# Strassen's seven block products for a float32 gate and up projection, and a new placement of the modulation columns

### Which function is being tuned?

```python
h = _rmsnorm(x, g_ffn) * (1.0 + sc2) + sh2           # 512 x 1024
x = x + gt2 * ((silu(h @ w_gate) * (h @ w_up)) @ w_down)   # w_gate, w_up: 1024 x 2816, w_down: 2816 x 1024
mod = silu(c) @ w_ada + b_ada                         # six vectors of 1024 for the first block
mod_2 = silu(c_2) @ ada_w_2[i] + ada_b_2[i]           # and for each layer of the second; also for c_ctx_2
```

### Which lines change?

Each 1024 x 256 tile of w_gate and w_up is seen as 2 x 2 blocks (halves of the 1024 inputs by halves of the 256 features), and h as 2 x 2 blocks (halves of the inputs by halves of the tokens). Strassen's scheme, in Winograd's form, computes the four result blocks by seven block products instead of eight: VectorE forms four sums of weight blocks for each tile and, once, four sums of blocks of h; TensorE runs seven products of four matmuls with 256 columns; ScalarE copies the first product out of PSUM, and VectorE combines the seven in seven operations. The silu and the product with the up half then run on SBUF, for two chunks at once. The modulation tiles are spread anew: 8 beside the second attention, 4 beside the merge, 3 beside the output projection, 9 beside gate and up, 24 beside the down product.

```diff
     left = list(range(len(SIDE)))
-    for stage, tiles, each in (("qk", 4, 1), ("va", 2, 1), ("cq", 3, 1), ("ckv", 1, 1), ("kr", 1, 1),
-                               ("ukv", 1, 1), ("uq", 4, 1), ("wo", 4, 1), ("ffn", 22, 2)):
-        for t in range(tiles):
+    for stage, tiles, each in (("qk", range(4), 1), ("va", range(2), 1), ("cq", range(3), 1), ("ckv", range(1), 1),
+                               ("kr", range(1), 1), ("ukv", range(1), 1), ("uq", range(4), 1), ("ga", range(8), 1),
+                               ("up", range(2), 2), ("wo", range(3), 1), ("ffn", range(4, 22, 2), 1), ("down", range(8), 3)):
+        for t in tiles:
...
-            r.add(("ffn", 2 * t + k))
+            r.add(("ffn", 2 * t + k)); b.add(("ffn", 2 * t + k), 4)
             side("ffn", 2 * t + k)
-        b.add(("ffn", t), 4)
...
+        WSUM = [wv(19456 - 2048 * k, 4, 4 * P).rearrange("p s (k n) -> p s k n", k=4) for k in range(2)]
+        HSUM = wv(13312, 4, 4 * C).rearrange("p s (k n) -> p s k n", k=4)
+        UTMP = wv(21504, 2, C)
+        P1SB = inv[:, C:2 * C]
...
+            pool.wait_ge(S["act_ready"], FC // 2)
...
-                for j in range(2):
-                    if t:
-                        act.wait_ge(*me.read(("ffn", t - 1), 2 + j))
-                    act.wait_ge(*me.full(("ffn", t), j))
-                    b = me.bank(("ffn", t), j)
-                    act.activation(SG[:, j, :], b[:, :], ACT.Silu).then_inc(me.freed(("ffn", t), j), 1)
+                for u in (2 * t, 2 * t + 1):
+                    if u:
+                        act.wait_ge(*me.read(("ffn", u - 1), 2))
+                    act.wait_ge(*me.full(("ffn", u), 0))
+                    act.activation(P1SB, me.bank(("ffn", u), 0)[:, 0:C], ACT.Copy).then_inc(S["p1_ready"], 1)
+                act.wait_ge(*me.read(("ffn", 2 * t), 3))
+                act.activation(SG[:, 0:2, :], SG[:, 0:2, :], ACT.Silu).then_inc(S["silu_ready"], 1)
...
+            def weight_sums(u):
+
+                dve.wait_ge(*me.landed(("ffn", u)))
+                w = me.slot(("ffn", u))[:, 0:DC * 256].rearrange("p (k n) -> p k n", k=DC)
+                a11, a12, a21, a22 = w[:, 0:4, 0:P], w[:, 4:8, 0:P], w[:, 0:4, P:2 * P], w[:, 4:8, P:2 * P]
+                s1, s2, s3, s4 = (WSUM[u % 2][:, k] for k in range(4))
+                v.tensor_tensor(s1, a21, a22, ALU.add).then_inc(me.stepped(), 1)
+                v.tensor_tensor(s3, a11, a21, ALU.subtract).then_inc(me.stepped(), 1)
+                dve.wait_ge(*me.steps())
+                v.tensor_tensor(s2, s1, a11, ALU.subtract).then_inc(me.stepped(), 1)
+                dve.wait_ge(*me.steps())
+                v.tensor_tensor(s4, a12, s2, ALU.subtract).then_inc(S["wsum_ready"], 1)
+
+            def token_sums():
+
+                dve.wait_ge(*me.next("h_ready", 2 * DC))
+                b11, b12, b21, b22 = (HT[:, 4 * k:4 * k + 4, C * n:C * n + C] for k in range(2) for n in range(2))
+                t1, t2, t3, t4 = (HSUM[:, k] for k in range(4))
+                v.tensor_tensor(t1, b12, b11, ALU.subtract).then_inc(S["hsum_ready"], 1)
+                v.tensor_tensor(t3, b22, b12, ALU.subtract).then_inc(S["hsum_ready"], 1)
+                dve.wait_ge(S["hsum_ready"], 1)
+                v.tensor_tensor(t2, b22, t1, ALU.subtract).then_inc(S["hsum_ready"], 1)
+                dve.wait_ge(S["hsum_ready"], 3)
+                v.tensor_tensor(t4, t2, b21, ALU.subtract).then_inc(S["hsum_ready"], 1)
+
+            def gather_products(u):
+
+                st = ("ffn", u)
+                b = [me.bank(st, k) for k in range(4)]
+                p1, p2, p3, p5, p7, p6, p4 = (b[k // 2][:, C * (k % 2):C * (k % 2) + C] for k in range(7))
+                u2, u4 = UTMP[:, 0, :], UTMP[:, 1, :]
+                top, low = SG[:, u % 2 * 2, :], SG[:, u % 2 * 2 + 1, :]
+                if u:
+                    dve.wait_ge(*me.steps())
+                    dve.wait_ge(*me.read(("ffn", u - 1), 1))
+                    dve.wait_ge(*me.read(("ffn", u - 1), 3))
+                if u > 1:
+                    dve.wait_ge(S["act_ready"], u // 2)
+                dve.wait_ge(*me.full(st, 0))
+                dve.wait_ge(*me.next("p1_ready"))
+                v.tensor_tensor(top[:, 0:C], P1SB, p2, ALU.add).then_inc(me.freed(st, 0), 1)
+                dve.wait_ge(*me.full(st, 1))
+                dve.wait_ge(*me.full(st, 2))
+                v.tensor_tensor(u2, P1SB, p6, ALU.add).then_inc(me.stepped(), 1)
+                dve.wait_ge(*me.steps())
+                v.tensor_tensor(u4, u2, p5, ALU.add).then_inc(me.stepped(), 1)
+                dve.wait_ge(*me.steps())
+                v.tensor_tensor(u2, u2, p7, ALU.add).then_inc(me.freed(st, 2), 1)
+                v.tensor_tensor(top[:, C:T], u4, p3, ALU.add).then_inc(me.stepped(), 1)
+                dve.wait_ge(*me.read(st, 2))
+                v.tensor_tensor(low[:, C:T], u2, p5, ALU.add).then_inc(me.freed(st, 1), 1)
+                dve.wait_ge(*me.full(st, 3))
+                v.tensor_tensor(low[:, 0:C], u2, p4, ALU.subtract).then_inc(me.freed(st, 3), 1)
+
             for t in range(4):
+                if t == 3:
+                    weight_sums(0)
                 for j in range(2):
                     add_back(("wo", t), j, 2 * t + j, mod1[:, 2, :], "x")
                 side("wo", t)
             norm(("n2", T, DC, x1, lambda c: acol[:, 1, c:c + 1], h1, "scaled"))
+            token_sums()
+            weight_sums(1)
             xc = lambda c: XC[:, c, T:A]
             hc = lambda c: HT[:, c, T:A]
             for t in range(FC // 2):
-                side("ffn", 2 * t)
-                side("ffn", 2 * t + 1)
-                for j in range(2):
-                    dve.wait_ge(*me.read(("ffn", t), j))
-                    dve.wait_ge(*me.full(("ffn", t), 2 + j))
-                    b = me.bank(("ffn", t), 2 + j)
-                    v.tensor_tensor(ACTF[:, 2 * t + j, :], b[:, :], SG[:, j, :], ALU.mult).then_inc(
-                        me.freed(("ffn", t), 2 + j), 1)
+                for u in (2 * t, 2 * t + 1):
+                    gather_products(u)
+                    if u + 2 < FC:
+                        weight_sums(u + 2)
+                    if u % 2:
+                        dve.wait_ge(*me.steps())
+                        dve.wait_ge(*me.read(("ffn", u), 3))
+                        dve.wait_ge(*me.next("silu_ready"))
+                        v.tensor_tensor(ACTF[:, 2 * t:2 * t + 2, :], SG[:, 0:2, :], SG[:, 2:4, :], ALU.mult).then_inc(
+                            S["act_ready"], 1)
+                    side("ffn", u)
                 if t == 6:
                     inverse((0, "n1c"), C)
                 if t == 7:
                     scale((0, "n1cb"), C, DC, xc, lambda c: ac2[:, 0, 1, 0, c:c + 1], hc, "scaled")
+            for t in range(FC // 2):
+                side("down", t)
...
+            def by_products(u):
+
+                st = ("ffn", u)
+                w = tile(st, DC, 256)
+                half = lambda k, n: HT[:, 4 * k:4 * k + 4, C * n:C * n + C]
+                wsum = lambda s: WSUM[u % 2][:, s - 1]
+                hsum = lambda s: HSUM[:, s - 1]
+                products = ((w[:, 0:4, 0:P], half(0, 0)), (w[:, 4:8, 0:P], half(1, 0)), (wsum(4), half(1, 1)),
+                            (wsum(1), hsum(1)), (wsum(3), hsum(3)), (wsum(2), hsum(2)), (w[:, 4:8, P:2 * P], hsum(4)))
+                for n, (lhs, rhs) in enumerate(products):
+                    if n % 2 == 0:
+                        for bank_free, count in me.free(st, n // 2):
+                            pe.wait_ge(bank_free, count)
+                    if n == 2:
+                        pe.wait_ge(*me.next("wsum_ready"))
+                    if u == 0 and n > 2:
+                        pe.wait_ge(*me.next("hsum_ready"))
+                    o = me.bank(st, n // 2)[:, C * (n % 2):C * (n % 2) + C]
+                    for k in range(4):
+                        if u == 0 and n < 2:
+                            pe.wait_ge(*me.next("h_ready"))
+                        last = mm(o, lhs[:, k, :], rhs[:, k, :], k == 0, k == 3)
+                    if n % 2 or n == 6:
+                        last.then_inc(me.fills(st, n // 2), 1)
+                spent.append((st,))
+
             for t in range(FC // 2):
-                g = tile(("ffn", 2 * t), DC, 256)
-                for j in range(2):
-                    dense((("ffn", t), j), g, P * j, P, h1, fresh="h_ready" if t + j == 0 else None)
-                spent.append((("ffn", 2 * t),))
-                u = tile(("ffn", 2 * t + 1), DC, 256)
-                for j in range(2):
-                    dense((("ffn", t), 2 + j), u, P * j, P, h1)
-                spent.append((("ffn", 2 * t + 1),))
+                by_products(2 * t)
+                by_products(2 * t + 1)
...
-                w = tile("down", 2, D, t)
+                w = tile(("down", t), 2, D)
+                pe.wait_ge(*me.next("act_ready"))
```

(31 more changed lines are left out.)

### What does the profiler show before the change?

How to read it: one execution, slowest core, us unless ns; L and a number is a source line. 1 busy time by engine, 2 the same in 40 slices (tenths; PEclk the granted TensorE clock), 3 DMA queues, 4 the chain that set the end, 5 groups by cost and what they waited for, 6 DMA issues and landing times.

```text
span 2803.2 us, 30624 instructions
## 1 busy us (share of the span) xinstructions
PE 2659.7 (95%) x12572; PEld 1246.5 (44%) x12572; DVE 884.6 (32%) x1698; ACT 456.7 (16%) x958; POOL 108.0 (4%) x109
## 2 busy tenths in 40 slices
PE   7999999999999999998969999999799969999999
PEld 3543444444444445755534444444455523333333
DVE  5444432378853002264140000000225242222222
ACT  2121222010010011133121111111213321111110
POOL 1000000000000000000011111111000000000000
PEclk9999999999999999999989999999899989999999
DMA  8622312345556211110249999999511039999996
GB/s 325 236 94 94 113 45 88 106 162 227 225 225 225 75 60 60 38 61 1 77 171 403 404 403 401 398 403 404 161 61 46 30 137 380 417 409 416 417 416 253
DMA packets 156860, 607.32 MB, mean 217 GB/s; under 512 B 12592, under 2 KB 80816, under 8 KB 98352
## 3 DMA queue, kind: packets, MB, share of 16 engines
q1 hardware_dynamic: 144624, 574.52, 52.4%
q0 software_dynamic: 10704, 27.89, 3.4%
q10 hardware_dynamic: 1456, 3.86, 0.4%
HBM read 594.67 MB, written 17.32 MB: 218 GB/s over the span
## 4 chain that ended last, share of the span: by engine, by line
PE 70%; issue 15%; DMA 8%; DVE 5%; ACT 2%; SPq 0%; POOL 0%; DVEq 0%; POOLq 0%; ACTq 0%
PE ps L1777 68%; DMA expert_sums_x<-W 5%; DMA ring<-in_w_in 1%; DVE stat L1306 1%; PE ps L1783 1%; DMA rev_rows<-rev_bias 1%; ACT W L877 1%; DVE W L1750 0%; PE ps L2400 0%; DVE prods L1149 0%; PE ps L2356 0%; DVE XC L1466 0%; DVE W L1635 0%; DVE W L1633 0%; DVE W L1638 0%
## 5 line engine op out<-in xcount | busy, mean ns | idle before, releaser
L1777 PE MATMUL ps<-HT,ring 128*128 128x512 f32 (+1 forms) x2128 | 864.2, 567 | 17.1 <-DMA ring<-in_w_in 6.0
L1777 PE MATMUL ps<-W 128*64 128x512 f32 (+7 forms) x3000 | 596.5, 503 | 26.4 <-ACT W L890 7.5
L1777 PEld LDWEIGHTS ps<-HT,ring 128*128 128x128 f32 x2128 | 405.8, 192 | 467.1 <-issue 451.7
L1777 PE MATMUL ps<-ring,W 128*64 128x512 f32 (+3 forms) x3168 | 467.0, 491 | 4.3 <-issue 2.6
L1777 PEld LDWEIGHTS ps<-W 128*64 128x64 f32 (+4 forms) x3000 | 238.8, 138 | 343.7 <-issue 292.5
L1777 PE MATMUL ps<-W,ring 128*128 128x512 f32 (+2 forms) x736 | 317.0, 592 | 2.4 <-DVE W L1375 1.2
L1777 PEld LDWEIGHTS ps<-ring,W 128*64 128x64 f32 (+2 forms) x3168 | 174.6, 126 | 275.9 <-issue 244.2
L1149 DVE CUSTOM_DVE_ANT_0 prods<-ring,cond,pcol 128x1024 f32<-128x1024 f32 x208 | 266.9, 1283 | 31.0 <-DMA ring<-in_w_ada_first 13.8
L1777 PEld LDWEIGHTS ps<-W,ring 128*128 128x128 f32 (+2 forms) x736 | 135.3, 184 | 183.0 <-issue 183.0
L1466 DVE SCALAR_TENSOR_TENSOR XC<-ps,mod,XC 128x512 f32<-128x512 f32 (+1 forms) x128 | 90.6, 716 | 352.6 <-PE ps L1777 318.5
L1660 DVE TENSOR_TENSOR W<-ps,W 128x512 f32<-128x512 f32 (+1 forms) x32 | 17.9, 558 | 509.9 <-PE ps L1777 509.9
(11 more groups left out here) (215 smaller groups left out, 1348.7 us busy)
## 6 DMA issues: line engine op xcount, KB each, us to landing
ring<-in_w_gate SPq DMA_DIRECT2D x139, 1024.0 KB, 9.0
ring<-in_w_up SPq DMA_DIRECT2D x75, 1024.0 KB, 11.5
W<-in_w_up SPq DMA_DIRECT2D x64, 1024.0 KB, 12.6
W<-in_w_down SPq DMA_DIRECT2D x64, 1024.0 KB, 11.6
HT<-in_w_down SPq DMA_DIRECT2D x64, 1024.0 KB, 12.1
ring<-in_ada_w SPq DMA_DIRECT2D x48, 1024.0 KB, 7.6
ring<-in_w_in SPq DMA_DIRECT2D x30, 1024.0 KB, 5.7
ring<-in_w_ada_rest SPq DMA_DIRECT2D x16, 1024.0 KB, 6.2
```

Of the source, the lines that this page charges most:

```text
L1777: ins = nc.tensor.matmul(o, l, r, start=start, stop=stop)
```

### How fast was the old version?

| | |
|---|---|
| time, median of 3 runs | 2806.1 us (2805.36 to 2807.01) |
| the profiled execution | 2805.18 us |
| its span | 2803.2 us, mean granted TensorE clock 0.984 |
| TensorE busy | 2659.7 us (95%) |
| VectorE busy | 884.6 us (32%) |
| ScalarE busy | 456.7 us (16%) |
| chain that ended last | TensorE 70%, issue 15%, DMA 8%, VectorE 5%, ScalarE 2% |
| gate and up stage | first and last silu start at 600.2 and 883.9 us |

### Did it help?

The kernel now needs 1.3% less time.

The changed kernel takes 2770.13 us (median, 2768.81 to 2771.6) against 2805.74 us, a ratio of 0.9872 with a 95% interval of 0.9855 to 0.989. The profiled execution took 2768.81 us, its span is 2767.0 us.

The account below looks back on a forecast made before the run. The prediction took TensorE to bound the kernel where the change acts, in gate and up. Its terms summed as 2806 - 33 - 2 + 2 + 1 = 2774 us, range 2764 to 2789.

Parts of the forecast that it names:

- The pace of the half-width matmuls: Gate and up: 256-column records at 218 to 226 ns each, so 26 to 38 us less, likeliest about 33.
- The first tile: Start of gate and up: half-width matmuls outrun the scaled rows, about 2 us lost again.
- the start of the down product: Where the down product begins after gate and up: 1 us lost.
- The work on VectorE: Gate and up: 6.2 us per tile, 7.5 with waits; about 20 us per 24 us pair, behind TensorE's shadow.
- The norm: Before gate and up: the modulation tile behind the last output add-back disappears, 2 us back.
- the other modulation tiles go where TensorE also has the longer work: Outside gate and up: 24 tiles, some 88 us of reductions, stand beside the down product's about 152 us; no loss counted.
- The rival: Gate and up: VectorE's chain takes 14.3 us per tile, TensorE waits, about 2817 us; chance of slower 0.05.

### Why the prediction held in size, and where its steps missed

The forecast was 2774 us, 32 us faster; measured were 2770.13 us, 35.6 us faster than 2805.74. The main cause is the one it named: TensorE bounds gate and up, and seven block products instead of eight leave an eighth of the columns out, 12.085 us per tile instead of 13.735. With an eighth product put back, which nobody reads, the kernel took 2807.09 us, 37 us more, the old time within 0.2%. With the new placement of the modulation tiles alone it took 2806.69 us, no gain at all.

**The pace of the half-width matmuls was mis-sized.** The forecast took 218 to 226 ns per record from rows after the feed-forward and came to 33 us less in gate and up. Measured: 215.8 ns, 36.3 us less over 22 tiles. The rows that it took were busy time divided by count, and the busy time of a run of records counts its last one whole, at 379 ns. The first line below is such a run of the changed kernel, the second the 96 records that the forecast took (start us, us, what):

```profile
605.67 3.62 PE L1853 MATMUL ps<-HT,ring 128*128 128x256 f32 x16
```

```profile
1177.37 20.94 PE L1777 MATMUL ps<-ring,HT 128*128 128x256 f32 x96
```

For 16 records 3.62 us are 226 ns each, though they follow each other every 215.8; for 96 in one run the tail weighs less, 218 ns. The trace before had the right pace too: the record behind the 96 starts at 1198.14, 20.77 us after their first, 216 ns each.

**The first tile lost 1.0 us more than before, not 2, and in part by the clock.** The forecast gave 2 us back there, because half-width matmuls would outrun the rows of h that the norm scales, and 1 us at the start of the down product. The step that reads the first tile's sixth product starts 13.26 us after its first matmul, where 48 records take 10.36; so 2.9 us are lost. The kernel before had lost 1.9 there already (8.75 us to the first silu, where 16 records take 6.87). In the changed kernel the first 16 records took 6.08 us instead of 3.45, at a granted clock of 0.50 from 590 to 596 us. In the kernel with the modulation tile behind the copy of the last head (told below) the clock was back at 1.00 from 590 us, the same records took 5.05 us, and they ended 0.6 us behind the last scaled row. So the rows can account for at most about 1.6 us, and the lower clock took 1.0 more. The start of the down product lost nothing more (a wait of 1.1 us against 1.2). The stage from first gate matmul to first down matmul fell from 307.26 to 271.88 us, 35.4 us, where the forecast had 30 net.

**The work on VectorE stayed in TensorE's shadow, as forecast.** The forecast had 6.2 to 7.5 us per tile for sums, combinations and the product; the timeline shows about 6.0 (four sums in 2.7 us, seven combinations in 2.7, half a product of 1.2), and 5.3 us for a modulation tile. From 660 to 700 us VectorE is busy 26.22 us of 40 and the matmuls wait for nothing. The slack is uneven: before the sixth product VectorE idles 5.25 to 5.98 us in a tile without a modulation tile, and 1.46 us in one with it. The Trainium skill ("VectorE: DVE Perf Modes", The TRN2 errata) has (N + 151) / 0.96 ns for a float32 sum of two tensors of N elements, 691 ns for 512 and 1224 for 1024; the trace has 683 to 692 and 1216 to 1226.

**The norm gave back 3.7 us, not 2.** The modulation tile that VectorE computed between the last add-back of the output projection and the norm's reciprocal went, and from the sum of squares to the first gate matmul the time fell from 10.78 to 7.09 us.

**The step that failed: "the other modulation tiles go where TensorE also has the longer work".** By this the modulation tiles moved out of gate and up would cost nothing. It counts work and not order. Beside the second attention, the tile of the last head stood ahead of the copy of that head's output, for which the merge waits: the wait rose from 1.2 to 4.1 us, and behind it the granted clock was 0.67 from 474 to 478 us, 1.7 us more until the norm. With the tile put behind the copy the wait was 1.2 us, the clock there 1.00, and the kernel took 2764.56 us, against 2770.13. In the two traces the spans differ by 36.2 us: 35.4 less in gate and up, 3.7 less at the norm, 0.3 less behind, and 3.2 more ahead of the norm, 1.5 up to the merge and 1.7 in it. So what the forecast undercounted, about 5 us in gate and up and 2 at the norm, was partly cancelled by a loss that it did not have; that the sum came closer than its terms is luck.

**The rival did not come.** The forecast's strongest way to end slower was a chain on VectorE of 14.3 us per tile, with TensorE waiting for banks and weight sums, about 2817 us. No such wait shows inside the stage. With the modulation tiles left where they were, two beside each weight tile, TensorE does wait: that kernel took 2931.36 us, in a single run. But it waits for weights, 110 us in all, and only 1.3 us for VectorE to free a bank: a weight tile is requested only when VectorE has emptied the slots ahead of it in the ring, and lands some 8 us later.

### What carries over to other kernels?

Where TensorE is busy without a wait and the other engines have room, leaving out columns pays in full, here even with 616 matmuls of half the width in place of 352. The weight loads, at 35.20 of 40 us, suggest that there is little room for narrower ones; no run tried it. Work moved into another engine's slack is placed by what stands behind it in that engine's queue: ahead of the one copy that the next stage waits for, 5.8 us of work put the copy off by 2.8 us here, and 1.7 us more went at a lower clock. A pace is read from an event that returns once per tile, or from the starts of a long run of records, not from busy time over count: short runs make it look slower.

### What was not expected of the hardware?

- A 4.06 us wait of TensorE at the start of the merge was followed by a granted clock of 0.67 between 474 and 478 us; a wait of 1.23 us at the same place left it at 1.00. Behind the norm the clock was 0.50 in both kernels, from 588 to 594 us before and from 590 to 596 us after, so that in the changed kernel it fell on the first 16 records of gate and up. The Trainium skill ("TensorE: Matmul & The Clock Gate", What's actually happening) has the two levels of 2.4 and 1.2 GHz; 1.00 and 0.50 are those, and 0.67 is a mean of both.
- Float32 matmuls of 256 columns cost half of those of 512 within 0.6%: 215.8 against 429.2 ns per record, with a weight load of 190 ns for each.
- The 24 modulation tiles of 1 MB beside the down product raised the traffic to 302 GB/s from 900 to 940 us (131 before) and cost TensorE nothing: the piece of the chain that holds the down product lasted 154.76 us in both kernels.
